# A twelfth expert weight slot, used earlier as a third ring buffer of the dense weights

## What was changed

The scratch room at the start of SBUF goes from 16 KB to 1 KB per partition. The freed room, with 1.5 KB taken from `small` (small arrays of the second block now lie over `csil`, which the modulation has done with), makes `spare`, a buffer of one slot (16 KB per partition), number 11. Expert slot `D0.3` (the twelfth) goes there; it is issued behind `KU0`'s load and the gate row. `G1.0` becomes the first reused slot, `G1.1` the second. Dense slots up to `WA` go through buffers 0, 1, 11 in turn. The two loads of `moba_table` move from GpSimd to ScalarE, behind the exponentials of attention units 6 and 7.

```diff
-SBUF_START = 16512
+SCRATCH = 1024
+SBUF_START = SCRATCH + 128
...
-BUFFERS = 11
-AHEAD = 11
+BUFFERS = 12
+AHEAD = 12
...
 def buffer_of(n):
     if n >= N_DENSE:
         i = n - N_DENSE
-        if i in (3, 9):
-            return 10 if i == 3 else 9
-        return EXPERT_CYCLE[(i - (i > 3) - (i > 9)) % len(EXPERT_CYCLE)]
+        if i in (3, 9, 11):
+            return {3: 10, 9: 9, 11: 11}[i]
+        return EXPERT_CYCLE[(i - (i > 3) - (i > 9) - (i > 11)) % len(EXPERT_CYCLE)]
     if STREAM[n] == "W2":
         return 5
-    return (n - (n > 2)) % 2 if n < SECOND else LATE.get(STREAM[n], (0, 4, 1)[(n - SECOND) % 3])
+    return (0, 1, 11)[(n - (n > 2)) % 3] if n < SECOND else LATE.get(STREAM[n], (0, 4, 1)[(n - SECOND) % 3])
...
-        small = sb("small", 1600)
+        small = sb("small", 1216)
+        spare = sb("spare", SLOT)
...
+                    released(eng, [k for k in STREAM[:SECOND] if BUFFER[STREAM.index(k)] == 11][-1])
+                    load_piece("D0.3", 0)
...
                     ins.then_inc(exps, 1)
+                    if u in (6, 7):
+
+                        both = [t_.rearrange("p (a b) -> p a b", a=4) for t_ in (tabs[:, 0:8 * CAUSAL], A["moba_table"])]
+                        i = u - 6
+                        eng.wait_ge(masked, 6 + 2 * i)
+                        eng.dma_start(both[0][:, i::2], both[1][:, i::2]).then_inc(moba_table_in[i], 16)
...
-                    both = [t_.rearrange("p (a b) -> p a b", a=4) for t_ in (tabs[:, 0:8 * CAUSAL], A["moba_table"])]
-                    for i in range(2):
-
-                        eng.wait_ge(masked, 6 + 2 * i)
-                        eng.dma_start(both[0][:, i::2], both[1][:, i::2]).then_inc(moba_table_in[i], 16)
...
-    nc = bacc.Bacc("TRN2", target_bir_lowering=False, num_devices=1)
+    nc = bacc.Bacc("TRN2", target_bir_lowering=False, num_devices=1, dynamic_dma_scratch_size=SCRATCH)
```

More of the change, by code:

```diff
@@ L118 @@
 BANK_OF = {name: n % 2 for n, name in enumerate(GROUPS)} | ROUTER
-REUSED = next(STREAM[n] for n in range(N_DENSE, len(STREAM)) if BUFFER[n] in BUFFER[N_DENSE:n])
+REUSED, SECOND_REUSED = [STREAM[n] for n in range(N_DENSE, len(STREAM)) if BUFFER[n] in BUFFER[N_DENSE:n]][:2]
 ORDER = DENSE + TAIL[:TAIL.index("ou11")] + ["lg0", "ls0"] + TAIL[TAIL.index("ou11"):]
@@ L254, in tiny @@
             used["small"] = a + cols
-            assert a + cols <= 1600
+            assert a + cols <= 1216
             return small[:, a:a + cols]
@@ L263, in slot @@
                 return parts[:, (b - 2) * SLOT:(b - 1) * SLOT]
-            return {4: qk, 5: tabs, 6: mo, 7: vvc}[b][:, 0:SLOT]
+            return {4: qk, 5: tabs, 6: mo, 7: vvc, 11: spare}[b][:, 0:SLOT]
         def slot_pieces(name):
+            if BUFFER[STREAM.index(name)] == 11:
+                return [spare[:, :]]
             if BUFFER[STREAM.index(name)] < 8 and name != REUSED:
@@ L304, in arrived @@
                 eng.wait_ge(half_in[0], 16)
-            if name == "G1.0":
+            if name == SECOND_REUSED:
                 eng.wait_ge(half_in[1], 16)
@@ L428, in build @@
         ccE = tiny(2 * KC)
-        csil = tiny(KC * 32).rearrange("p (c v) -> p c v", c=KC)
+        csil_room = tiny(KC * 32)
+        csil = csil_room.rearrange("p (c v) -> p c v", c=KC)
         gates = tiny(48).rearrange("p (t i) -> p t i", t=TOK)
@@ L438, in build @@
         cst = tiny(48).rearrange("p (i n) -> p i n", i=3)
[L439 to L443, removed]
+        mx2, nm2, sm2, sk2, rc2 = (csil_room[:, 32 * i:32 * i + 32] for i in range(5))
         scl = tiny(4 * KC).rearrange("p (i c) -> p i c", i=4)
-        aff = tiny(32).rearrange("p (t e) -> p t e", t=TOK)
-        rst = tiny(8)
-        logit = tiny(2 * E).rearrange("p (t e) -> p t e", t=TOK)
+        aff = csil_room[:, 160:192].rearrange("p (t e) -> p t e", t=TOK)
+        logit = csil_room[:, 192:224].rearrange("p (t e) -> p t e", t=TOK)
+        rst = csil_room[:, 224:232]
         shift = tiny(E)
@@ L453, in build @@
         work = view(pt, 1280, 256)
-        top8 = tiny(8)
+        top8 = csil_room[:, 232:240]
         chose = tiny(2 * E)
@@ L769, in _ @@
                     eng.dma_start(ring[:, SLOT // 2:SLOT - 1536], stream[n, :, 1536 + SLOT // 2:]).then_inc(slot_in[b], 16)
-                elif name == "G1.0":
+                elif name == SECOND_REUSED:
                     eng.dma_start(slot(name)[:, SLOT // 2:], stream[n, :, SLOT // 2:]).then_inc(slot_in[b], 16)
```

## The computation

```python
x = first_block(x, norm_pre, w_in, cmp_*, w_branch_a, w_branch_b, w_o, norm_post)
# projections with w_in, sparse / window / MoBA attention, then the branches:
#   gate_a * (ya @ w_branch_a) + gate_b * (yb @ w_branch_b), then @ w_o

# second block
mod = silu(c) @ w_mod + b_mod              # modulation vectors
h  = modulate(rmsnorm(x), shift, scale)
x  = x + g_a * token_mixers(h, hc, ...)    # latent and window attention
aff = softmax(h2 @ w_router)               # 16 experts, each takes 32 tokens
a = xs @ w_gate[e]; u = xs @ w_up[e]
y = (silu(a) * u) @ w_down[e] * val
x = rmsnorm(x + g_f * scatter(y), norm_final)
```

## The kernel as it stood

| what | value |
|---|---|
| time, 3 runs | 634.44, 635.72, 636.17 us; median 635.72 |
| span of the profiled execution, first to last instruction | 632.1 us |
| its own device time | not recorded |
| PE busy | 568.5 us (90%) |
| DVE, ACT, POOL busy | 298.7, 213.9, 38.9 us |
| moved by DMA | 193.36 MB, mean 306 GB/s |
| share of the chain that ended last | PE 65%, DMA 20% (ring loads 19%) |
| split of a quarter: ACT copy (L859), DVE subtract (L2216) | 1055 ns, 1222 ns each |

### Its profile

The page is one execution under the profiler, slowest core; times in us unless marked ns, Lnnn a source line. Parts: engine busy times, 40 slices in busy tenths (PEclk is TensorE's granted clock), DMA queues, the critical chain, the costliest instruction groups (busy, mean ns, idle before and its releaser), DMA issues.

```text
span 632.1 us, 8828 instructions
## 1 busy us (share of the span) xinstructions
PE 568.5 (90%) x3510; PEld 372.4 (59%) x3510; DVE 298.7 (47%) x701; ACT 213.9 (34%) x453; POOL 38.9 (6%) x68
## 2 busy tenths in 40 slices
PE   8999999999999999999998999999989765675685
PEld 7988977777867887868774444455443411321232
DVE  2556467675668977774747766234220100100002
ACT  3345443654523622665337754131110100100002
POOL 2000000000000000010004433000000000000000
PEclk9999999999999999999999999999999997897899
DMA  9984965659679887435658333768999999999994
GB/s 358 331 284 166 378 272 199 255 227 383 268 311 432 321 302 290 173 113 234 245 242 336 163 101 134 311 244 324 399 430 427 425 428 426 428 423 431 426 419 175
DMA packets 23069, 193.36 MB, mean 306 GB/s; under 512 B 4211, under 2 KB 5619, under 8 KB 11253
## 3 DMA queue, kind: packets, MB, share of 16 engines
q1 hardware_dynamic: 21732, 190.11, 75.4%
q0 software_dynamic: 288, 1.57, 0.6%
q10 hardware_dynamic: 1008, 1.12, 0.6%
HBM read 191.21 MB, written 1.06 MB: 304 GB/s over the span
## 4 chain that ended last, share of the span: by engine, by line
PE 65%; DMA 20%; DVE 6%; ACT 3%; SPq 2%; issue 1%; POOL 1%; ACTq 0%; POOLq 0%; DVEq 0%
PE bank L1240 27%; DMA ring<-in_stream 19%; PE bank L1904 6%; PE bank L1217 5%; PE bank L1228 5%; PE bank L1840 2%; PE bank L1286 2%; PE bank L1768 2%; PE bank L1703 2%; PE bank L1555 2%; PE bank L1826 2%; SPq L833 2%; PE bank L1616 1%; PE bank L1950 1%; PE bank L1662 1%
## 5 line engine op out<-in xcount | busy, mean ns | idle before, releaser
L1240 PE MATMUL bank<-weight_parts,u_parts 128*128 128x512 f32 (+1 forms) x384 | 116.5, 386 | 0.8 <-DVE weight_parts L2216 0.4
L1240 PEld LDWEIGHTS bank<-weight_parts,u_parts 128*128 128x128 f32 x384 | 69.9, 188 | 17.0 <-issue 2.7
L2216 DVE TENSOR_TENSOR weight_parts<-ring,weight_parts 128x1024 fp32r<-128x1024 f32 x56 | 66.5, 1222 | 23.9 <-ACT weight_parts L859 21.9
L859 ACT ACTIVATE weight_parts<-ring 128x1024 fp32r<-128x1024 f32 x56 | 57.2, 1055 | 14.5 <-PE bank L1240 14.1
L1240 PE MATMUL bank<-weight_parts,x_parts 128*128 128x512 f32 (+1 forms) x128 | 48.4, 378 | 0.0
L1240 PE MATMUL bank<-u_parts,weight_parts 128*128 128x256 f32 x192 | 36.5, 286 | 0.9 <-DVE weight_parts L2216 0.7
L1193 POOL TENSOR_TENSOR small<-small 128x1 f32<-128x1 f32 (+1 forms) x14 | 8.5, 608 | 417.8 <-DVE small L2649 200.0
L921 ACT ACTIVATE sp<-sp,small 128x128 f32<-128x128 f32 (+1 forms) x48 | 21.3, 444 | 32.0 <-DVE small L2125 32.0
L1240 PEld LDWEIGHTS bank<-u_parts,weight_parts 128*128 128x128 f32 x192 | 30.4, 191 | 2.4 <-issue 1.2
L1141 ACT ACTIVATE sp<-bank 128x512 f32<-128x512 f32 x4 | 2.4, 597 | 74.1 <-PE bank L1904 74.1
L2621 DVE SCALAR_TENSOR_TENSOR sp<-sp,bank 128x512 f32<-128x512 f32 x4 | 2.7, 685 | 52.2 <-ACT sp L1141 52.2
(11 more groups left out here) (367 smaller groups left out, 1064.1 us busy)
## 6 DMA issues: line engine op xcount, KB each, us to landing
ring<-in_stream SPq DMA_DIRECT2D x35, 2048.0 KB, 9.7
qk<-in_stream SPq DMA_DIRECT2D x9, 2048.0 KB, 12.5
parts<-in_stream SPq DMA_DIRECT2D x9, 2048.0 KB, 20.0
tabs<-in_stream SPq DMA_DIRECT2D x6, 2048.0 KB, 17.1
mo<-in_stream SPq DMA_DIRECT2D x5, 2048.0 KB, 26.9
vvc<-in_stream SPq DMA_DIRECT2D x5, 2048.0 KB, 30.0
ring<-in_stream SPq DMA_DIRECT2D x6, 1024.0 KB, 6.4
vvc<-in_vecs SPq DMA_DIRECT2D x12, 512.0 KB, 8.6
```

The source lines that it names most:

```text
L859: ins = act.activation(dst, src, ACT.Copy, scale=scale)
L1240: ins = pe_.matmul(o, lhs(a, c, i), rhs(b, c, i), start=(c == 0 and n == 0), stop=(c == chunks - 1 and n == 2))
L2216: dve.tensor_tensor(quarter(low, name, q), quarter(slot(name), name, q), quarter(high, name, q).bitcast(F32), ALU.subtract).then_inc(split ...
```

## Expected

TensorE's ordered work bounds the kernel to about 437 us, then loads do in the expert stage. 635.7 + 8.2 + 1.0 - 4.9 - 0.5 = 639.5 us; predicted 639.3, range 635.5 to 642.5.

## On the chip

Change in run time: +1.2%.

| | before | after |
|---|---|---|
| median, us | 635.08 (634.20 to 636.17, 4 runs) | 641.99 (640.76 to 642.91, 4 runs) |
| ratio to before, 95% interval | | 1.0125 (1.0102 to 1.0147) |
| profiled execution: span, us | 632.1 | 640.3 (its device time 642.14) |
| first reuse of an expert buffer, us | 436.92 | 449.87 |

A forecast was written before the change was run, and what follows sets the result against it.

The forecast's parts named there:

- the release that WA waits for, and when it lands: Buffer 0, dense loads: WA waits for modulation product 5 to release M5 at 176.0 us, and lands near 183.8.
- nothing absorbs the delay: Between wa00 and the expert stage: TensorE is nearly full, so the first reuse moves by the same amount.
- DMA is at 67% just before the reuse: Expert stage: DMA at 67% just before the first expert buffer is reused, then 429 GB/s at full share.
- the gain: Expert stage: D0.3 loaded in the attention stage leaves 2.1 MB less after the first reuse, saving 4.9 us.
- That is 8.2 us of stall on TensorE: Ahead of wa00: it begins near 186.1 us, after WA's first quarter is split, instead of 177.9.
- The 1 us that was added for the outputs and transposes behind wa00: Before ybT0: ScalarE and VectorE hold back work for gA11, unit 11 and yb behind WA's splits, about 1 us.
- The 0.5 us for the third buffer: Dense loads: weights can come earlier, but TensorE hardly waits for them; a gain of 0.5 us.
- The way to the other side: At WA's load: idle queue or DMA's idle time leaves 3 us stall, ending at 633.3; faster by over 0.3%: 0.14.

## Afterwards

### Why the prediction was right in its mechanism and wrong in its size

The prediction said 639.3 us, 3.6 above the 635.7 it started from (its terms add up to 639.5). The change cost 6.9 us.

**The main cause.** The first branch weight, WA, was placed in the buffer of a modulation weight, M5, which is free only when a matrix product has read it, right before WA itself is needed. So WA's load goes out at 176.06 us instead of 159.78, and TensorE stands still from 177.9 to 188.4 us ahead of wa00, the first product with WA. With WA in the new buffer instead, and all else of the change kept, the kernel took 630.22 us against 641.99 for the change and 634.32 for the kernel before on that chip. That one buffer number costs 11.8 us by these medians, 12.6 by the ratios to the kernel before; without it the change is a gain.

**Right: the release that WA waits for, and when it lands.** The prediction followed the buffer numbers and found that WA would wait for the modulation product. It put the issue at 176.06 and the landing at 183.8 us, from a load of equal size that had taken 7.7 us. Both came out so: ScalarE's first copy of WA starts at 183.78.

**Right: nothing absorbs the delay.** It is 12.92 us when wa00 ends and 12.95 us at the first reuse of an expert buffer, 256 us later. The prediction's reason, that TensorE's ordered work sets the pace up to there, holds. Its reading that DMA is at 67% just before the reuse does not: that window, 434 to 441 us, has the reuse inside it, and from 427 to 434 us DMA's share was 99%.

**Right: the gain.** The forecast was 4.9 us for one slot of bytes less behind the first reuse (2.1 MB at 429 GB/s). That tail went from 195.18 to 190.43 us, 4.75 less. It is 190.4 to 190.6 us in all four profiled kernels that load the twelfth slot early, and 195.2 and 194.3 us in the two that do not. With the twelfth slot alone the kernel took 630.21 us against 634.32.

**Mis-sized, the step that failed: "That is 8.2 us of stall on TensorE", with about 1 us behind it.** The prediction let wa00 start as soon as the first quarter of WA was split, and priced nothing else of the stall. The cost was 12.9 us, not 9.2. Two terms were missing:

- 2.3 us for a result bank. wa00 writes the bank that gA11, the gate product ahead of it, had filled. ScalarE empties it, but in its fixed order only after all four copies of WA. Before the change this did not matter, because the copies were done early and the bank was free at 175.15 + 0.58 = 175.7 us. The first quarter of WA was ready at 184.87 + 1.22 = 186.1 us, just where the prediction had wa00 start; the bank was free at 187.58 + 0.57 = 188.15; wa00 started at 188.41. The prediction said that ScalarE would hold back its work for gA11, and did not ask who waits for that work. With the four splits put behind that work in the order of ScalarE and VectorE, wa00 started 1.4 us after the first subtract began instead of 3.5 us, and TensorE's idle time fell by 2.1 us. The trace names the subtract, not the bank, as what ended TensorE's wait; the reordered kernel is what shows the bank.
- 2.2 us for the clock. Windows of the changed kernel show it (from:to, us; length; busy us of PE, PEld, DVE, ACT, POOL with counts; granted clock, DMA share, GB/s):

```profile
177.90:188.40 10.50, 0.03 (x1) 0.02 (x1) 3.53 (x4) 4.38 (x5) 0.00 (x0) 0.58 0.96 407
188.40:193.40 5.00, 4.99 (x12) 3.93 (x13) 3.69 (x11) 0.00 (x0) 0.00 (x0) 0.53 1.02 436
...
192.00:193.00 1.00, 1.00 (x4) 0.81 (x3) 0.19 (x2) 0.00 (x0) 0.00 (x0) 0.50 1.00 426
193.00:194.00 1.00, 1.00 (x7) 0.65 (x5) 0.31 (x1) 0.00 (x0) 0.00 (x0) 0.93 1.07 459
```

TensorE's granted clock fell during the stand, and wa00 ran at 0.50 of full speed, the 1.2 GHz level, until about 193 us; it took 5.02 us instead of 2.83, for which the clock had been 1.00. The size is not the same each time: wa00 took 5.25 us behind a gap of 10.56 us in the kernel with the third buffer alone, and 4.66 us behind one of 8.36 us with the splits moved. The Trainium skill (TensorE: Matmul & The Clock Gate, Part 1: The HAM clock gate) says that an idle TensorE drops to 1.2 GHz and that the matmuls which follow start there; the trace agrees, with 0.50 granted behind a gap of 10.5 us. The kernel before showed the same kind of fall in its starved expert stage (clock 0.83 from 520 to 560 us), so the term could have been asked for.

The 1 us that was added for the outputs and transposes behind wa00 was not there: in both kernels the transposes follow wa00 without a wait, and the product behind them waits 0.40 us. It was hidden rather than absent: with the splits of WA moved and wa00 earlier, the transposes waited 1.15 us for VectorE. The 0.5 us for the third buffer cannot be read from these runs. The transposes ahead of wa00 begin at 177.32 us in both kernels, and with the buffer harmless the time was 630.22 us against 630.21 without it. But in single traces their start lies anywhere from 176.43 to 177.32 us with three buffers, and at 177.32 and 178.98 us with two.

So the sum should have been 8.4 (start of wa00, before the bank) + 2.3 + 2.2 - 4.75 = 8.2 us by the spans. The 8.4 is the predicted 8.2 counted from 177.68 us, where wa00 began before. The medians say 6.9, the interval of the ratio 6.5 to 9.3 us. The measured time, 641.99 us, lies in the range, 635.5 to 642.5, but near its end: the forecast difference of 3.6 us is about half of the measured one.

**The way to the other side did not open.** It supposed that DMA's free time ahead of the first reuse, or a transfer on idle queues, would take up most of the stall. The idle queue was already in the 7.7 us: DMA had moved nothing from 159.0 to 159.7 us, just ahead of the load of WA that this figure comes from. And the loads issued ahead of the first reuse wait for TensorE's own progress, so they moved with it: the load into `x_sb` ahead of the reuse went out at 431.41 us before and at 444.36 us after, 12.95 us later.

### What to carry to other kernels

When a ring gets another buffer, list for each slot which release it now waits for, and when that release comes against when the slot is needed: a ring with more buffers can load a slot later than a smaller one, if slots are released in different ways. When a wait is found, price three things: the wait itself, what the engines that waited do next in their fixed order and who needs it, and the lower clock that TensorE may start with (here 2.2 us behind a gap of 10.5). When one such wait is taken out, look for the next one behind it: here 1.15 of the 2.1 us came back as a wait for another bank. In a stage that is bound by bytes, a slot loaded ahead is worth about its bytes over the bandwidth: 2.1 MB at 429 GB/s are 4.9 us, and here it gave 4.1 us by the medians and 4.75 by the tail.

### What the runs showed of the hardware beyond what was expected

The granted clock can fall in a busy stretch too. At the router, where short products and transposes come ahead of products of 128x512 results from activations and the identity, TensorE is busy all the time. In the change as it is the clock stayed full (window first, clock third from the end):

```profile
439.20:444.50 5.30, 5.25 (x25) 2.99 (x25) 4.02 (x17) 2.03 (x6) 0.30 (x1) 1.00 1.01 417
```

With WA in buffer 11, over the same work:

```profile
426.00:432.50 6.50, 6.50 (x23) 3.73 (x23) 3.79 (x16) 2.03 (x6) 0.03 (x1) 0.74 0.97 395
```

With the splits of WA behind the work for gA11:

```profile
437.00:443.80 6.80, 6.80 (x25) 3.88 (x25) 4.66 (x19) 2.03 (x6) 0.32 (x1) 0.75 0.95 394
```

Of six profiled kernels, three show the lower clock there: these two and the one with the third buffer alone. Taken by single microseconds, the clock in the kernel with the moved splits is 1.00 up to 438 us, 0.50 from 439 to 441 and 1.00 again from 442 on, and TensorE is busy in each of them. The lower clock held x_sb's loads back by about 1.5 us: from tz's second load to the next one of x_sb it is 5.87 us in the kernel with the moved splits (437.78 to 443.65) and 4.40 in the change as it is (439.96 to 444.36). Whether it belongs to a kernel or to an execution is open, since each was profiled once, and no run here shows what sets it off. It is why the saving of the moved splits, still 1.3 us ahead of the router, was down to 0.1 us at the first reuse, and it sets how far such small terms can be read from a single trace.
